# The first weight unit of each sub-layer gets a place of its own, and its split moves ahead of the sub-layer change

**Profile.** The page is one execution under the profiler, slowest core; times in us unless marked ns, Lnnn a source line. Parts: engine busy times, 40 slices in busy tenths (PEclk is TensorE's granted clock), DMA queues, the critical chain, the costliest instruction groups (busy, mean ns, idle before and its releaser), DMA issues.

```text
span 3583.3 us, 47500 instructions
## 1 busy us (share of the span) xinstructions
PE 3411.0 (95%) x19430; PEld 2763.6 (77%) x19436; DVE 1821.6 (51%) x2632; ACT 1171.9 (33%) x1746; POOL 160.7 (4%) x136
## 2 busy tenths in 40 slices
PE   8999989899999999998799999989999999999999
PEld 7887776778888888767588888656888877578887
DVE  6667536622343223898642235795323358953233
ACT  2222334522233222442342224335322232542222
POOL 0000000000000000000000001230000022200000
PEclk8999999999999999999999999999999999999999
DMA  6555221122222222220022222210222221112222
GB/s 259 184 183 191 91 88 48 59 83 102 97 82 100 94 100 99 81 82 4 13 92 97 94 94 95 73 70 24 94 94 94 95 94 71 48 54 94 94 94 82
DMA packets 47845, 330.28 MB, mean 92 GB/s; under 512 B 5312, under 2 KB 5568, under 8 KB 9280
## 3 DMA queue, kind: packets, MB, share of 16 engines
q1 hardware_dynamic: 41216, 290.09, 22.4%
q0 software_dynamic: 6464, 37.80, 2.9%
HBM read 325.77 MB, written 2.10 MB: 91 GB/s over the span
## 4 chain that ended last, share of the span: by engine, by line
PE 82%; DVE 12%; ACT 4%; issue 1%; DMA 0%; SPq 0%; DVEq 0%; ACTq 0%
PE PS L2136 24%; PE PS L2138 24%; PE PS L2137 24%; DVE WL L2645 2%; PE PS L319 1%; DVE A L1148 1%; ACT WH L2435 1%; DVE M L1147 1%; PE PS L394 1%; PE PS L2215 1%; PE PS L376 1%; PE PS L1493 1%; PE PS L324 1%; PE PS L931 1%; DVE A L1353 1%
## 5 line engine op out<-in xcount | busy, mean ns | idle before, releaser
L2645 DVE TENSOR_TENSOR WL<-RAW,WH 128x2048 fp32r<-128x2048 f32 x264 | 614.4, 2327 | 308.8 <-ACT WH L2435 308.7
L2136 PE MATMUL PS<-EH,WH 128*128 128x512 f32 (+1 forms) x1536 | 575.9, 375 | 22.8 <-DVE EL L2810 9.1
L2136 PE MATMUL PS<-HH,WH 128*128 128x512 f32 (+1 forms) x1456 | 549.0, 377 | 33.1 <-ACT A L2475 7.0
L2137 PE MATMUL PS<-EL,WH 128*128 128x512 f32 (+1 forms) x1536 | 572.6, 373 | 0.0
L2138 PE MATMUL PS<-EH,WL 128*128 128x512 f32 (+1 forms) x1536 | 572.3, 373 | 0.0
L2435 ACT ACTIVATE WH<-RAW 128x2048 fp32r<-128x2048 f32 x264 | 503.9, 1909 | 186.1 <-PE PS L2138 177.3
L2137 PE MATMUL PS<-HL,WH 128*128 128x512 f32 (+1 forms) x1456 | 539.1, 370 | 0.0
L2138 PE MATMUL PS<-HH,WL 128*128 128x512 f32 (+1 forms) x1456 | 538.9, 370 | 0.0
L2684 DVE TENSOR_TENSOR A<-SG,PS 128x512 f32 (+1 forms) x132 | 90.8, 688 | 771.5 <-ACT SG L2570 771.5
L2570 ACT ACTIVATE SG<-PS 128x512 f32<-128x512 f32 x132 | 79.1, 599 | 1062.3 <-PE PS L2138 1062.3
L2136 PE MATMUL PS<-WH,AH 128*128 128x512 f32 x1056 | 412.8, 391 | 0.3 <-DVE CV L2867 0.3
(11 more groups left out here) (418 smaller groups left out, 3789.8 us busy)
## 6 DMA issues: line engine op xcount, KB each, us to landing
RAW<-in_w SPq DMA_DIRECT2D x264, 1024.0 KB, 4.8
E<-in_ada POOLq DMA_DIRECT2D x28, 1024.0 KB, 5.1
E<-in_ada SPq DMA_DIRECT2D x4, 1024.0 KB, 11.8
G<-in_ada SPq DMA_DIRECT2D x4, 1024.0 KB, 19.7
X<-in_x SPq DMA_DIRECT2D x1, 2048.0 KB, 13.8
X<-in_xn POOLq DMA_DIRECT2D x1, 2048.0 KB, 11.7
out_x<-A SPq DMA_DIRECT2D x4, 512.0 KB, 2.7
R<-in_row_ffn_post POOLq DMA_DIRECT2D x4, 256.0 KB, 3.1
```

What stands on the lines that cost most here:

```text
L2136: nc.tensor.matmul(out, wh, xh, start=start, stop=False)
L2137: nc.tensor.matmul(out, wh, xl, start=False, stop=False)
L2645: nc.vector.tensor_tensor(WL[:, w % 2, :], RAW[:, w % 2, :], WH[:, w % 2, :].bitcast(F32), ALU.subtract).then_inc(w_lo, 1)
```

**Timings so far.**

| what | before |
|---|---|
| time, median of 3 runs (range) | 3586.86 us (3585.73 to 3587.97) |
| profiled execution: its time, its span | 3584.97 us, 3583.3 us |
| busy in the span: TensorE, VectorE, ScalarE | 3411.0, 1821.6, 1171.9 us |
| splits, 264 units: ScalarE L2435, VectorE L2645 | 503.9 us (1909 ns each), 614.4 us (2327 ns each) |
| chain of waits that ended last | 82% TensorE, 12% VectorE, 4% ScalarE |
| mean granted clock of TensorE | 0.982 |

**Task.**

```python
# first block (sub-layers 0 to 2); mod is made from c, w_ada and b_ada
h = modulate(x, norm_pre_g[l, 0], shift[:, 0], scale[:, 0])
h = swiglu(h, ffn_w_gate[l, 0], ffn_w_up[l, 0], ffn_w_down[l, 0])
x = x + 0.5 * (1 + gate[:, 0, None, :]) * rms_norm(h, norm_post_g[l, 0])
h = modulate(x, norm_pre_g[l, 1], shift[:, 1], scale[:, 1])
h = hybrid_mixer(h, w_in[l], ...)
x = x + (1 + gate[:, 1, None, :]) * rms_norm(h, norm_post_g[l, 1])
...
# second block (3 to 5): swiglu, mixer, swiglu, with a norm before and after, no shift
x = x + 0.5 * rmsnorm(f, ffn1_norm_post[l])
...
# third block (6 to 9): mixer, swiglu, mixer, swiglu, with a norm before only
x = x + jnp.einsum('bsf,fd->bsd', jax.nn.silu(gate) * up, w_down[layer])
```

**Modification.** Four things are done. The first unit of a sub-layer is no longer put in WH and WL but in memory that is free at that time: the upper part of A (AWH, AWL) after an ffn, AH and AL after a mixer. Its split is issued before `boundary`, at the end of the sub-layer. The other units alternate between the two buffers without it, so that the second unit takes the buffer of the last sub-layer's second-last unit, and the third that of its last. Inside `boundary`, ScalarE's split of the second unit stands where that of the first stood, and VectorE's stands after all eight `lo` pieces of the first half; `leaves(3)` stands behind it (before: after four pieces). The scaling of the token blocks 2 and 3 goes from ScalarE (`scaled`) to VectorE (`normed`). Where the next sub-layer has a shift, the shifted sum of every second piece is written by ScalarE (L2500's place) instead of VectorE. Last, copying the gains' rows (`gains`) and waiting for the mixer's own loads (`m1_loads`) move behind the splits at the start of sub-layers 1 and 2.

```diff
@@ -129,6 +129,9 @@
         RAW = sb("RAW", [P, 2, UNIT])
         WH = sb("WH", [P, 2, UNIT], F32R)
         WL = sb("WL", [P, 2, UNIT], F32R)
+        with nc.sbuf_tensor("A_HEAD", [P, 12, S], F32), nc.sbuf_tensor("AWH", [P, UNIT], F32R) as AWH, \
+             nc.sbuf_tensor("AWL", [P, UNIT], F32R) as AWL:
+            pass
         A = sb("A", [P, KF, S])
         R = sb("R", [P, S])
         R0 = sb("R0", [P, S])
...
@@ -175,6 +178,22 @@
         def const(name, n=P, rows=slice(0, P)):
             return CN[rows, cn[name]:cn[name] + n]
 
+        ASIDE, BEFORE, latest_, w_ = {}, {}, [None, None], 0
+        for s_, sub_ in enumerate(plan["subs"]):
+            if s_ and plan["subs"][s_ - 1]["kind"] == "ffn":
+                ASIDE[w_] = (AWH[:], AWL[:])
+            elif s_:
+                ASIDE[w_] = tuple(x[:].rearrange("p a b s -> p (a b s)") for x in (AH, AL))
+            w_ += sum(c for _, c in sub_["units"])
+        PLACE, n_ = {}, 0
+        for w_ in range(n_w):
+            if w_ in ASIDE:
+                PLACE[w_], BEFORE[w_] = ASIDE[w_], None
+            else:
+                PLACE[w_], BEFORE[w_] = (WH[:, n_ % 2, :], WL[:, n_ % 2, :]), latest_[n_ % 2]
+                latest_[n_ % 2] = w_
+                n_ += 1
+
         EPS_COL = PV[:, cols["eps"]:cols["eps"] + 1]
         raw_loaded = [sem("raw_loaded0"), sem("raw_loaded1")]
         ada_loaded = [sem(f"ada_loaded{n}") for n in range(ADA_SLOTS)]
...
@@ -587,7 +606,7 @@
         def pool_mix1(pool):
             if plan["ada"]:
                 pool.wait_ge(ada_used, ADA)
-            pool.wait_ge(w_used, M1_START)
+            pool.wait_ge(w_used, M1_START + 1)
             pool.wait_ge(hl_done, M1_HL)
             pool.dma_start(WT1, T["sgu_w"]).then_inc(m1_loads, 16)
             for x, name in ((LNG, "ln_g"), (LNB, "ln_b"), (SGB, "sgu_b")):
...
@@ -658,17 +677,18 @@
             def done(n):
                 act.wait_ge(w_used, w + n + 1)
 
-            h["gains"](1)
+            split(w + 2)
             done(0)
             chain(nc.scalar.activation(F1, PM[0][0:8, :], ACT.Identity, bias=PV[0:8, cols["fox_b"]:cols["fox_b"] + 1]))
             nc.scalar.activation(F2, F1, ACT.Abs).then_inc(proj_evac, 1)
-            split(w + 2)
             for n in (1, 2):
                 done(n)
                 for c in range(2):
                     m = 2 * (n - 1) + c
                     nc.scalar.activation(U1[:, m, :], PM[(1 + m) % 8][:], ACT.Gelu_apprx_tanh).then_inc(proj_evac, 1)
                 split(w + n + 2)
+                if n == 1:
+                    h["gains"](1)
             done(3)
             split(w + 5)
             act_token_blocks(act, t, w + 5, lambda i: nc.scalar.activation(
...
@@ -722,10 +742,10 @@
 
         def dve_mix1(dve, t, sub, h):
             w, split, chain = t("w"), h["split"], h["chain"]
+            for n in range(5):
+                split(w + n + 2)
             dve.wait_ge(m1_loads, 4 * 16)
             nc.vector.memset(WT1[64:P, :, 0:64], 0.0).then_inc(wt_masked, 1)
-            for n in range(5):
-                split(w + n + 2)
 
             base = t("proj")
             for i in range(NT):
...
@@ -2138,8 +2158,7 @@
                 return nc.tensor.matmul(out, wl, xh, start=False, stop=stop)
 
             def blocks(w):
-                return (WH[:, w % 2, :].rearrange("p (b c) -> p b c", c=P),
-                        WL[:, w % 2, :].rearrange("p (b c) -> p b c", c=P))
+                return tuple(x.rearrange("p (b c) -> p b c", c=P) for x in PLACE[w])
 
             def unit_arrives(w, i=0):
                 pe.wait_ge(w_hi, w + 1 + i)
...
@@ -2430,9 +2449,9 @@
                 if w >= n_w:
                     return
                 act.wait_ge(raw_loaded[w % 2], 16 * (w // 2 + 1) + 8 * i)
-                if w >= 2:
-                    act.wait_ge(w_used, w - 1 + i)
-                nc.scalar.activation(WH[:, w % 2, :], RAW[:, w % 2, :], ACT.Copy).then_inc(w_hi, 1)
+                if BEFORE[w] is not None:
+                    act.wait_ge(w_used, BEFORE[w] + 1 + i)
+                nc.scalar.activation(PLACE[w][0], RAW[:, w % 2, :], ACT.Copy).then_inc(w_hi, 1)
 
             def rsqrt(n=KD, bank=None):
 
...
@@ -2499,45 +2518,42 @@
                     if nxt["shift"]:
                         ins = nc.scalar.activation(to, turned_block(k, 0, 256), ACT.Identity, bias=col(nxt["shift"], k),
                                                    scale=col(nxt["pre"], k))
+                        if k % 2:
+                            ins.then_inc(hh_done, 1)
+                            if n >= 2:
+                                act.wait_ge(hl_done, t("hl") + n - 1)
+                            nc.scalar.activation(SG[:, 1, 256 * half:256 * half + 256], turned_block(k, 0, 256), ACT.Identity,
+                                                 bias=col(nxt["shift"], k), scale=col(nxt["pre"], k)).then_inc(y_made, 1)
+                            return
                     else:
                         ins = nc.scalar.activation(to, turned_block(k, 0, 256), ACT.Copy, scale=col(nxt["pre"], k))
                     ins.then_inc(hh_done, 1)
-
-                def scaled(i):
-                    act.wait_ge(root_ready, t.add("root_ready"))
-                    nc.scalar.activation(HG[:, i, :], XT[:, i, :], ACT.Copy, scale=stat(i, 6)).then_inc(xs_done, 1)
 
                 for i in (0, 1):
                     if post:
                         square_out(i)
                         root_out(i)
                     square_in(i)
+                    if onward and i == (0 if last_w + 1 in ASIDE else 1):
+                        split(last_w + 1)
                 if not onward:
                     square_in(2)
                     square_in(3)
                 else:
-                    split(last_w)
                     if post:
                         square_out(2)
                     for n in range(4):
                         hi(n)
-                    if post:
-                        square_out(3)
-                    else:
+                    if not post:
                         square_in(2)
-                    split(last_w + 1)
                     for n in range(4, KD):
                         hi(n)
                     if post:
+                        square_out(3)
                         root_out(2)
                         root_out(3)
                         square_in(2)
-                    else:
-                        square_in(3)
-                    scaled(2)
-                    if post:
-                        square_in(3)
-                    scaled(3)
+                    square_in(3)
                     for n in range(KD, 2 * KD):
                         hi(n)
                 t.add("x", NT)
...
@@ -2573,11 +2589,11 @@
                     nc.scalar.activation(AH[:, n % 2, :, :], A[:, bass.ds(2 * n + 2 * i, 2), :], ACT.Copy)\
                         .then_inc(ah_done, 1)
 
-                if s in MADE and s:
-                    gains(s)
                 for u in (0, 1):
                     silu(u)
                     split(w + u + 2)
+                if s in MADE and s:
+                    gains(s)
                 with act.Fori(0, KF - 4, 2) as i:
                     for u in (2, 3):
                         silu(u, i)
...
@@ -2604,6 +2620,8 @@
                     after_down(1, i)
                 after_down(DOWN - 3)
                 t.add("w", DOWN)
+                act.wait_ge(al_done, t.add("ah", DOWN) - 1)
+                split(t("w"))
 
             act.wait_ge(params, N_PARAMS)
             if plan["ada"]:
...
@@ -2642,7 +2661,7 @@
                 if w >= n_w:
                     return
                 dve.wait_ge(w_hi, w + 1 + i)
-                nc.vector.tensor_tensor(WL[:, w % 2, :], RAW[:, w % 2, :], WH[:, w % 2, :].bitcast(F32),
+                nc.vector.tensor_tensor(PLACE[w][1], RAW[:, w % 2, :], PLACE[w][0].bitcast(F32),
                                         ALU.subtract).then_inc(w_lo, 1)
 
             def rsqrt(n=KD, bank=None):
...
@@ -2780,9 +2800,6 @@
                     dve.wait_ge(sqx_done, t("sqx") + i + 1)
                     chain(nc.vector.tensor_scalar(stat(i, 4), stat(i, 8), -0.5 / D, -0.5 * EPS, ALU.mult, ALU.add))
                     root = newton(i, stat(i, 9))
-                    if onward and i >= 2:
-                        root.then_inc(root_ready, 1)
-                        return
                     chain(root)
                     dve.wait_ge(x_done, t("x") + i + 1)
                     if onward:
...
@@ -2801,6 +2818,12 @@
                     if nxt["shift"]:
                         dve.wait_ge(hh_done, hh0 + n + 1)
                         y = SG[:, k % 2, at]
+                        if k % 2:
+                            dve.wait_ge(y_made, t.add("y_made"))
+                            nc.vector.tensor_tensor(to, y, high.bitcast(F32), ALU.subtract).then_inc(hl_done, 1)
+                            return
```

(20 more changed lines are left out.)

**Estimate beforehand.** TensorE was taken to bound the kernel, with only its 172 us of idle time to be won. The terms 12 + 7 + 14 = 33 us gave 3554 us; 3555 us was predicted, range 3541 to 3574 us.

**Effect.** The edit saved 1.3% of the run time.

The kernel after takes 3539.92 us (median of 4, 3538.87 to 3540.44), the kernel before 3586.32 us (3585.73 to 3587.97) beside it: 46.4 us less, a ratio of 0.987 with a 95% interval of 0.9852 to 0.9887. The profiled span goes from 3583.3 to 3538.5 us, by 44.8 us.

The account below looks back on a forecast made before the run.

Parts of the forecast that it names:

- TensorE's two waits for the low half of the third 1 MB weight unit: Starts of sub-layers 1 and 2: 12.9 us of waits, 11 to 12 us taken away by moving both obstacles behind the splits.
- the mixer's own loads were named as what held the split in sub-layer 1: Start of the mixer: the third unit's split said to stand behind the mixer's own loads; part of the 11 to 12 us.
- The changes 0 to 1 and 1 to 2: Two sub-layer changes with shift: split leaves VectorE's chain, half the shifted sums leave VectorE; 3 to 4 us each, 7 together.
- The seven others: Seven sub-layer changes without shift: 1.5 to 2.5 us each, about 14 us together.
- The 2.5 us read from one change without a norm: Change called 7 to 8: ScalarE's 1.90 us split, the 0.90 us issue and longer earlier ScalarE work cost TensorE about 2.5 us.
- the 0.9 us called issue: Change called 7 to 8: the second unit's low half came late by 0.90 us; this was to go.
- the waits for turning, 14.9 us: TensorE's waits for turning token blocks 2 and 3, 14.9 us in all, were to remain in good part.
- The way to the other side: Nine changes: VectorE's later block 3 work delays second unit and late turnings 3 to 4 us each; unlikely, slower over 0.2%: 0.04.
- The 3596 us named for it: Whole kernel: time near which the case of block 3 holding up the second unit and late turnings was to end.

**Why the prediction was right in direction and too small.**

The kernel became 46.4 us faster; 3555 us was predicted, with a range from 3541 us, and 3539.9 us was measured, 1 us below it. The main cause of the gain is where the weight splits stand among the other work of ScalarE and VectorE. Two experiments show it. At the starts of sub-layers 1 and 2 the third unit's split stood behind other work, and TensorE waited for it: with only this order changed in the kernel before, it took 3568.2 us, 19.0 us less. At the nine sub-layer changes the first unit's split stood ahead of work that TensorE waits for: with it put back in the kernel after, and ScalarE's second split again between its fourth and fifth high piece, that took 3559.0 us, 19.1 us more. Scaling two of the four token blocks on VectorE (8.9 us when put back alone) and sharing the shifted sums between VectorE and ScalarE (6.1 us) are the rest; the parts overlap and don't add up exactly.

- TensorE's two waits for the low half of the third 1 MB weight unit, 6.1 us in sub-layer 1 and 6.8 us in sub-layer 2, were to give 11 to 12 us. The mechanism was right, both went wholly. The size was wrong, and this is the clearest step that failed: idle time alone was counted. TensorE came out of each wait at half clock, with products 0.43 instead of 0.23 us apart, so that the two starts gave 8.3 and 9.3 us, 17.6 us in all against 12.9 us of waits. The trace before had it, in a mean granted clock of 0.982 and in the stretches behind the waits (0.64 and 0.70), and the prediction did not look. That the idle time was the reason is shown by the kernel before with the two gaps filled with unused products: the clock there was 1.00 and the products behind were done 2.0 and 2.3 us sooner, though the kernel as a whole took the same time, 3587.1 against 3587.2 us. The Trainium skill says in "TensorE: Matmul & The Clock Gate", section "What's actually happening", that a hardware block sets the clock to 1.2 or 2.4 GHz by how busy the array has been; the two traces agree, with 0.64 behind the wait and 1.00 behind the filled gap. One reading was off: the mixer's own loads were named as what held the split in sub-layer 1, but VectorE stood idle for 4.1 us after they had landed, until ScalarE's half of the split was done.
- The changes 0 to 1 and 1 to 2, which have a shift, were to give 3 to 4 us each, 7 us. They gave 6.3 and 5.8 us: 4.4 us each up to the fourth turning (TensorE's transpose of the last of the four token blocks), and 1.9 and 1.4 us in the second half of the tokens, which the prediction left out though the shared sums act there too. With all the sums back on VectorE just these two changes were longer. The scaling, which the prediction gave no worth, is in it as well: with it back on ScalarE each was 1.4 us longer up to the fourth turning.
- The seven others were to give 1.5 to 2.5 us each, 14 us. In sum they gave 16.5 us, but not evenly: 3.1 to 3.5 us at the four with a norm behind them, 1.1 us at the three without. The 2.5 us read from one change without a norm was thus too much for its kind. Its rows were taken for the change from 7 to 8 and belong to that from 8 to 9, but the three are alike (20.6 us each). The 1.7 us that TensorE waited for a low piece there and the 0.9 us called issue went, but block 3, put behind the split, became the next thing that it waited for, 1.5 us at each. For the four with a norm the scaling was given no worth at all. It was said that the waits for turning, 14.9 us, remain in good part; they are 9.1 us, and with the scaling back on ScalarE they are 13.6 us and the four changes 1.4 to 1.9 us longer each. Without it the four gave 1.6 to 2.0 us, inside the 1.5 to 2.5 us. The scaling lasts 0.75 us on VectorE and 1.15 us on ScalarE, and it no longer stands on the same engine as the squaring of the next block. The Trainium skill says in "Trainium Architecture — The Big Picture", section "The five engines, in one table", that simple arithmetic is up to about three times faster per element on VectorE than on ScalarE; here it is 1.5 times for 128x1024 in float32.
- The way to the other side, that block 3 in its later place holds up the second unit, was real but small: 5.5 and 4.6 us of new waits in nine changes (2.9 us at the longest), against 3 to 4 us feared at each. The 3596 us named for it do not come out of its terms either: 3554 us and nine times 3 to 4 us give 3581 to 3590 us. At the changes without a norm it would have made a loss (15.3 against 14.7 us between the second and third turning) had the splits stayed where they were.

The predicted 12 + 7 + 14 = 33 us stand against 17.6 + 12.1 + 16.5 = 46.2 us, less 1.4 us that other stretches were longer.

**What to carry to other kernels.**

A wait of TensorE can cost more than its idle time: here 6.1 and 6.8 us of waiting cost 8.3 and 9.3 us. Look at the granted clock in the stretch after each long wait before you price it. When work moves from one engine to another, price not only its length on each, but what the old engine can do in the meantime: the scaling was worth 1.5 us at each of six sub-layer changes, where two scalings shorter by 0.4 us each give 0.8 us. Preparing the next stage's first data in memory that happens to be dead at the end of the last stage takes that work out of the busiest part of the program; it is the earlier place in the order that pays, as the kernel with the memory kept and the splits put back took 19.1 us more.

**What was not expected of the hardware.**

Local gains from the clock need not reach the end. In the kernel with the gaps filled, 4.2 us were won at two places in the trace, and the time was the same (3587.14 against 3587.18 us). Stretches at half clock lay at other places, in mixers and at sub-layer changes, 135.7 us in all against 131.1 us, and unchanged sub-layers took 0.9 to 2.0 us more. Why they fall where they do was not tried. So differences of 2 us between two of these kernels say nothing about a single edit unless the trace shows them at its place.
